# A hybrid GLA and mLSTM layer step: first norm, gate turn and denominator copies moved in the order, and sample keys zeroed by ScalarE's scale column

## The chip, the cores and the metric

The kernel runs on all 8 cores of one Trainium2 chip. Each core works alone, with no traffic between cores. The metric is the device time in microseconds of the slowest core. The engines are named as the profile names them: PE is TensorE's matmul (PEld its weight load), DVE is VectorE, ACT is ScalarE, POOL is GpSimd, SP is SyncE, whose queue issues most of the loads.

## The reference

One layer of a streaming encoder, for a prompt of 1024 frames and 8 running streams of 16 frames, at a model width of 1024, in float32:

```
h   = RMSNorm(x);  p = h @ w_in
o_A = GLA(p_A)     4 heads, state S_t = diag(a_t) S_{t-1} + k_t^T v_t
o_B = mLSTM(p_B)   4 heads, C_t = f C_{t-1} + i k_t^T v_t, n_t likewise,
                   h_t = (q_t C_t) / max(|q_t . n_t|, e^{-m_t}), stabilised by a running max m
x   = x + concat(o_A, o_B) @ w_out
x   = x + (gelu(causal dwconv3(x' W_g)) * (x' W_u)) @ W_d,   x' = RMSNorm(x)
y   = RMSNorm(x)
```

It gives y for the prompt and for the streams, and the new states of both (S, C, n, m, and the last rows of the convolution).

## The kernel before, in words

Each core owns 128 frames of the prompt and one stream. Its window has T = 146 columns: 16 sample frames, 2 frames of halo, 128 own frames. The 896 frames ahead of the window are a prefix in 7 tiles of 128; a core computes of them only what the states at its window's start need (keys, values and gates).

Every weight unit (128 columns of a matrix, 512 KB) and every prompt tile comes through a ring of 8 slots that SP's queue fills in the order of `STREAM`; a slot is loaded again when its last reader is done. The function `schedule` gives one list of steps, and every engine goes through this list and issues its share of each step, so the list is the order of each engine's own queue. Every instruction of VectorE and ScalarE waits for the one before it (`Counted`). Engines wait for each other by semaphores. Small results of TensorE go to a few banks of PSUM handed out in turn (`Ring`); a bank's next user waits until its owner has emptied it.

The stages that the change touches, in order of time:

**First stage, first norm.** GpSimd multiplies the prompt tiles by the norm's gain (L400); for each, ScalarE rounds a high half (`xp`, L827) and VectorE subtracts it to get the low half (L1063). TensorE multiplies a tile and the weights in three products of the halves per 128 rows (`pre`, L539 to L541). Group 0 has 280 columns and 7 blocks, one for each tile; two banks take turns, so block i+2 waits until ScalarE has emptied block i (L842 to L845). `norm1` is the window's first norm: one product spreads the sum of squares (`spread_sum`, L548), VectorE adds epsilon and takes the reciprocal (L1075, L1076), ScalarE takes the root (L808). VectorE waits for the root in the same step, and the evacuations of the window's projections need it (`rstd1`).

**Second stage, gate turn.** After group 0 ScalarE squares the prefix tiles and VectorE scales the gates (`prefix_rstd`, L1093, L1094). TensorE turns the scaled gates (`gates_turned`, L562), ScalarE copies them out of PSUM (L860), and `decay_z` (L569) uses the copy. Between these steps stand blocks of group 1 (256 columns, emptied at L848) and the splitting of further weights (`split`, L823 on ScalarE, L1058 on VectorE), which waits for their load.

**Third stage, u and the keys.** TensorE sums u over the 7 prefix tiles (`u_`, L616 to L618). For each, ScalarE converts the tile (`xu`, L907), GpSimd subtracts the low half (L427), and TensorE uses both; the step `("xu", i + 2)` follows `("u", i)` in the list. Between them TensorE turns values and keys (`turn`, `turn_late`, `turn_gk`), and ScalarE copies them out of PSUM; the mLSTM keys get a scale for each row (`colq1`, L957; `colq2`, L969). The 16 sample rows must leave the prompt's keys: in `turn_late` and `turn_gk` VectorE copies them to `mk_s` and `gk_s` (L1292, L1297) and writes zeros over them (L1293, L1298). `prefix_over` (L1267) spreads the normalisers to `nrep` for the denominators (L1275), which are used much later by `mixed_m`. `rows_spread` (L1304 to L1306) empties the spread row weights; `key_query` (L680) takes the next turn of those banks. `u_turned` (L1395) empties u.

Of the kernel before, what the change touches and what calls it, by code (L numbers as in the profile page):

```python
# [16 lines left out]
F32 = mybir.dt.float32  # L17
# [11 lines left out]
LB = 16  # L29
# [10 lines left out]
H = 4  # L40
# [54 lines left out]
def schedule():  # L95
# [34 lines left out]
    o += [("u_turned",)] + scores[0:4]  # L130
# [26 lines left out]
class Ring:  # L157
# [13 lines left out]
    def bank(self, name):  # L171
        return self.banks[self.at[name]]
# [12 lines left out]
MISC_OWNER = {"norm1": "dve", "gates_turned": "act", "decay_z": "dve", "suffix": "act", "total": "dve", "largest": "dve",  # L185
# [46 lines left out]
def build(nc, a, o):  # L232
# [5 lines left out]
    with ExitStack() as top:  # L238
# [10 lines left out]
        with nc.sbuf_tensor("ring_lo", [P, SLOTS, D], F32R) as ring_lo:  # L249
# [21 lines left out]
                                  ("colq1", [2 * H], F32), ("colq2", [2 * H], F32), ("den", [T], F32)])  # L271
# [193 lines left out]
        def _(pe):  # L465
# [85 lines left out]
            def norm1():  # L551
                pe.wait_ge(sem("ones_set"), 3)
                pe.wait_ge(sem("squares1"), 3)
                spread_sum(("norm1",), xsq[:, 0, :])
# [183 lines left out]
            def state_g(p):  # L738
                b = begin(("state_g", p))
                pe.wait_ge(sem("gk_turned"), 1)  # L740
                pe.wait_ge(sem("gv_turned"), 2)
                pe.wait_ge(sem("gk_zeroed"), 1)
                sides = ((0, P, "gk1", "gv1"), (0, T2, "gk2", "gv2"), (DV, LB, "gk_s", "gv1"))
                for n, (at, rows, keys, values) in enumerate(sides):
                    for e in range(2):
                        u = pe.matmul(b[e * DK:(e + 1) * DK, at:at + DV], nat[keys][0:rows, p, e * DK:(e + 1) * DK],
                                      nat[values][0:rows, 2 * p + e, 0:DV], start=n == 0, stop=n > 0, skip_group_check=True)
                end(u)

            def state_m(h):  # L750
                b = begin(("state_m", h))
                pe.wait_ge(sem("mk_turned"), 1)
                pe.wait_ge(sem("mk_zeroed"), 1)
# [16 lines left out]
            steps = {"mm": mm, "pre": pre, "norm1": norm1, "gates_turned": gates_turned, "decay_z": decay_z, "suffix": suffix,  # L770
# [26 lines left out]
        def _(act):  # L797
# [153 lines left out]
            def turn(x):  # L951
                wait_filled(act, ("turn", x))
                src = bank(("turn", x)).rearrange("p (h d) -> p h d", h=H)
                if x == "mk":
                    act.wait_ge(sem("misc_taken_dve"), misc.taken(("row_columns",)))
                    for h in range(H):
                        S(act.activation(nat["mk1"][:, h, :], src[:, h, :], ACT.Copy, scale=nat["colq1"][:, H + h:H + h + 1]),  # L957
                          "mk_scaled")
# [60 lines left out]
            def conv(f):  # L1019
                act.wait_ge(sem("convolved"), f + 1)  # L1020
                if f >= 2:
# [8 lines left out]
                     "norm1": lambda: root(rstd1[:, :]), "prefix_rstd": lambda: root(std[:, :]),  # L1030
# [9 lines left out]
        def _(dve):  # L1040
# [31 lines left out]
            def norm(x, out):  # L1072
# [3 lines left out]
                V(dve.reciprocal(out, out), "to_root")  # L1076
                await_root()

            def norm1():
                norm(("norm1",), rstd1[:, :])  # L1080
# [186 lines left out]
            def prefix_over():  # L1267
# [161 lines left out]
            steps = {"window": window, "split": split, "xp": xp, "norm1": norm1, "prefix_rstd": prefix_rstd, "decay_z": decay_z,  # L1429
                     "decay_logs": decay_logs, "suffix": suffix, "total": total, "largest": largest, "largest_spread": largest_spread,  # L1430
                     "prefix_end": prefix_end, "evac": evac, "window_gates": window_gates, "window_rows": window_rows, "decay_w": decay_w,
                     "decay_window": decay_window, "level_keys": level_keys, "level_queries": level_queries, "prefix_over": prefix_over, "u_turned": u_turned, "sigmoid": sigmoid, "row_columns": row_columns,
                     "turn_late": turn_late, "turn_gk": turn_gk, "rows_spread": rows_spread, "weights": weights, "key_query": key_query,
# [105 lines left out]
```

## Time and profile before

| | us |
|---|---|
| median of 3 runs | 429.34 (427.77 to 430.66) |
| the profiled execution | 427.47 |
| its span, core 1, the slowest | 425.6 |
| spans of the 8 cores | 420.6 to 425.6 |
| PE busy | 403.6 (95%) |
| DVE busy | 203.7 (48%) |
| ACT busy | 123.7 (29%) |
| POOL busy | 67.8 (16%) |

The profile is of one execution, on its slowest core. A span runs from a core's first to its last instruction. The granted clock is the share of TensorE's full speed that the chip granted in a stretch; it has two levels, 2.4 GHz and 1.2 GHz, so a mean of 0.8 tells that part of the stretch ran at half speed. A number in brackets behind an instruction is the time that its engine stood idle ahead of it, with what ended that.

### The profile page before, as it was taken

The numbers are of one execution on the slowest core, as the hardware profiler recorded it, in microseconds if no ns is written. First come the engines' busy times: TensorE is split into PE (matmuls) and PEld (weight loads), VectorE is DVE, ScalarE is ACT, GpSimd is POOL, SyncE is SP. The second block draws the span as 40 slices with busy tenths as digits, with TensorE's granted clock in tenths as the row PEclk, the third lists the DMA queues.
The fourth block names the chain that finished last, engine by engine and source line by source line (L and its number), as shares of the span: only waits on it lengthen the run. The fifth ranks groups of instructions, "written<-read, shape, count | busy, mean of one in ns | idle before, by whom it ended". The sixth has DMA issues, their size and how long they took to land.

```text
span 425.6 us, 7781 instructions; the slowest of 8 cores (420.6 to 425.6 us)
## 1 busy us (share of the span) xinstructions
PE 403.6 (95%) x3102; PEld 388.5 (91%) x3102; DVE 203.7 (48%) x443; ACT 123.7 (29%) x242; POOL 67.8 (16%) x61
## 2 busy tenths in 40 slices
PE   1989989999999999989999999999999999999991
PEld 1989989999999999979889978999999999999991
DVE  1775245354356026995646474546545545510003
ACT  2445861842355541543010221112000000021111
POOL 1995000002000029651000000040000000000000
PEclk9989999999999999998999995999999999999998
DMA  7987494300302018332443132299988888855921
GB/s 198 338 262 167 160 244 161 99 2 0 100 2 74 28 32 270 105 117 82 149 150 100 50 105 94 59 279 291 330 273 264 272 254 272 261 200 210 298 87 56
DMA packets 20217, 69.09 MB, mean 162 GB/s; under 512 B 2706, under 2 KB 3510, under 8 KB 20182
## 3 DMA queue, kind: packets, MB, share of 16 engines
q1 hardware_dynamic: 18918, 66.77, 49.3%
q0 software_dynamic: 688, 1.22, 1.5%
q10 hardware_dynamic: 576, 0.61, 0.7%
q8 instruction: 25, 0.41, 0.4%
q14 instruction: 10, 0.08, 0.1%
HBM read 67.16 MB, written 1.43 MB: 161 GB/s over the span
## 4 chain that ended last, share of the span: by engine, by line
PE 83%; DVE 9%; DMA 3%; POOL 3%; ACT 1%; issue 1%; ACTq 0%; DVEq 0%; POOLq 0%; SPq 0%
PE banks L513 35%; PE banks L498 10%; PE banks L539 7%; PE banks L540 7%; PE banks L541 7%; DMA xw<-in_xw 2%; DVE m_qx L1263 2%; POOL ring L400 2%; PE banks L524 1%; DVE m_qx L1264 1%; PE banks L696 1%; DMA ring<-in_xn 1%; POOL a_ks L394 1%; PE banks L630 1%; PE banks L714 1%
## 5 line engine op out<-in xcount | busy, mean ns | idle before, releaser
L513 PE MATMUL banks<-hw,ring 128*128 128x146 f32 x1168 | 152.3, 291 | 9.2 <-DMA ring<-in_w 9.2
L513 PEld LDWEIGHTS banks<-hw,ring 128*128 128x128 f32 x1168 | 149.6, 193 | 9.3 <-DMA ring<-in_w 9.2
L539 PE MATMUL banks<-p_w_hi,p_hT_hi 128*128 128x256 f32 (+1 forms) x280 | 82.0, 293 | 1.8 <-ACT p_gt L845 1.8
L540 PE MATMUL banks<-p_w_lo,p_hT_hi 128*128 128x256 f32 (+1 forms) x280 | 80.0, 286 | 0.0
L541 PE MATMUL banks<-p_w_hi,p_hT_lo 128*128 128x256 f32 (+1 forms) x280 | 79.7, 285 | 0.0
L539 PEld LDWEIGHTS banks<-p_w_hi,p_hT_hi 128*128 128x128 f32 x280 | 53.4, 191 | 2.3 <-ACT p_gt L845 2.0
L540 PEld LDWEIGHTS banks<-p_w_lo,p_hT_hi 128*128 128x128 f32 x280 | 53.4, 191 | 0.2
L541 PEld LDWEIGHTS banks<-p_w_hi,p_hT_lo 128*128 128x128 f32 x280 | 53.4, 191 | 0.0
L498 PE MATMUL banks<-f_hid,ring 128*128 128x146 f32 x352 | 44.0, 287 | 0.0
L498 PEld LDWEIGHTS banks<-f_hid,ring 128*128 128x128 f32 x352 | 43.9, 189 | 0.0
L1023 ACT ACTIVATE f_ge<-f_c 128x146 f32<-128x146 f32 x22 | 7.2, 325 | 71.8 <-DVE f_c L1410 71.8
L1188 DVE TENSOR_TENSOR xw<-banks,xw 128x146 f32<-128x146 f32 x8 | 2.5, 310 | 40.2 <-PE banks L498 40.2
L427 POOL TENSOR_TENSOR ring_lo<-ring,i_x 128x1024 fp32r<-128x1024 f32 x7 | 18.4, 2627 | 8.9 <-ACT i_x L907 8.8
L1058 DVE TENSOR_TENSOR p_w_lo<-ring,p_w_hi 128x1024 fp32r<-128x1024 f32 (+2 forms) x12 | 15.3, 1272 | 8.1 <-ACT p_w_hi L823 7.9
L1183 DVE TENSOR_TENSOR f_g<-banks,f_rstd 128x146 f32<-128x146 f32 x22 | 6.8, 310 | 25.7 <-PE banks L513 25.6
L616 PE MATMUL banks<-i_kg,i_x 128*128 128x256 f32 x56 | 17.6, 315 | 0.0
L853 ACT ACTIVATE a_ks<-banks,wsr 128x128 f32<-128x128 f32 x28 | 10.3, 368 | 25.0 <-PE banks L541 24.5
L1410 DVE SCALAR_TENSOR_TENSOR f_c<-f_g,taps,f_c 128x146 f32<-128x146 f32 x44 | 16.3, 371 | 1.6
L617 PE MATMUL banks<-l_kg,i_x 128*128 128x256 f32 x56 | 16.4, 293 | 0.0
L618 PE MATMUL banks<-i_kg,ring_lo 128*128 128x256 f32 x56 | 16.4, 293 | 0.0
L1063 DVE TENSOR_TENSOR p_hT_lo<-ring,p_hT_hi 128x1024 fp32r<-128x1024 f32 x7 | 13.4, 1912 | 6.0 <-ACT p_hT_hi L827 5.9
L400 POOL TENSOR_TENSOR ring<-ring,cols 128x1024 f32<-128x1024 f32 x7 | 16.0, 2322 | 0.1
(320 smaller groups left out, 499.0 us busy)
## 6 DMA issues: line engine op xcount, KB each, us to landing
ring<-in_w SPq DMA_DIRECT2D x103, 512.0 KB, 5.4
ring<-in_xn SPq DMA_DIRECT2D x14, 512.0 KB, 5.4
ring<-in_xp SPq DMA_DIRECT2D x7, 512.0 KB, 10.2
m_masks<-in_masks SPq DMA_DIRECT2D x1, 657.0 KB
xw<-in_xw SPq DMA_DIRECT2D x1, 292.0 KB, 3.7
xw<-in_xw ACTq DMA_DIRECT2D x1, 292.0 KB, 8.2
out_y<-f_y SPq DMA_DIRECT2D x2, 146.0 KB, 2.7
out_y<-f_y ACTq DMA_DIRECT2D x2, 146.0 KB, 2.9
```

The source lines that it names most:

```text
L400: pool.tensor_tensor(x, x, cols[:, K_N1:K_N1 + KD].unsqueeze(2).to_broadcast([P, KD, P]), ALU.mult).then_inc(sem("x_gained"), 1)
L427: G(pool.tensor_tensor(ring_lo[:, n, :], ring[:, n, :], hi["x"][:, i % 2, :].bitcast(F32), ALU.subtract), "xu_lo")
L498: u = pe.matmul(out, ring[:, slot_of(("w", JOB["down0"] + n // 8)), n % 8 * P:(n % 8 + 1) * P], ff["hid"][:, f, :], start=f == 0, stop=f = ...
L513: u = pe.matmul(out, ring[:, slot_of(("w", j)), k * P:(k + 1) * P], mov[:, k, :], start=n == 0, stop=n == KD - 1)
L539: pe.matmul(out, x_hi, w_hi, start=k == 0, stop=False)
L540: pe.matmul(out, x_hi, w_lo, start=False, stop=False)
L541: u = pe.matmul(out, x_lo, w_hi, start=False, stop=k == KD - 1)
L616: pe.matmul(to, x_hi, kg_hi, start=i == 0 and k % 2 == 0, stop=False, skip_group_check=True)
L617: pe.matmul(to, x_hi, kg_lo, start=False, stop=False, skip_group_check=True)
L618: u = pe.matmul(to, x_lo[:, at], kg_hi, start=False, stop=i == NP - 1, skip_group_check=True)
L1058: V(dve.tensor_tensor(lo, src, hi.bitcast(F32), ALU.subtract), "w_lo" if n == len(parts) - 1 else None)
L1410: V(dve.scalar_tensor_tensor(out=c, in0=g[:, f, j:j + T], scalar=taps[:, f, j:j + 1], in1=c, op0=ALU.mult, op1=ALU.add), "convolved" if j ...
```

## The change

Three groups of steps are moved, and one is done by another engine.

- `norm1` is cut in two. TensorE's part is now the step `spread1`, in the place where it was. VectorE's add and reciprocal (`norm1`) stand one prompt tile later, and the root with VectorE's wait for it (`root1`) stands after ScalarE's emptying of blocks 0 to 2. The evacuations that need the root move behind it.
- The two `gates_turned` stand behind the splitting of mv3 and behind block 2 of group 1.
- The copies to `nrep` become a step of their own, `denominators`, just ahead of `u_turned`.
- `row_columns` gets a copy of the sample rows' scales (`colq_s`), zeros the same rows of the scale column, and fills a column `prompt` of ones and zeros. ScalarE scales the keys by these columns, so that their sample rows come out as zero, and copies the sample rows from PSUM itself. VectorE's copies and zeroings of keys are gone.

```diff
-    o += [("xp", 0), ("mm", "gq0"), ("xp", 1), ("xp", 2), ("norm1",)] + pre(0, 0) + [("evac", "gk0"), ("xp", 3)] + pre(0, 1)
-    o += [("evac", "gk1"), ("xp", 4)] + pre(0, 2) + [("evac", "gate"), ("xp", 5)] + pre(0, 3) + [("xp", 6)] + pre(0, 4)
-    o += split("mv0") + pre(0, 5) + split("mv1") + pre(0, 6)
+    o += [("xp", 0), ("mm", "gq0"), ("spread1",), ("xp", 1), ("xp", 2)] + pre(0, 0) + [("xp", 3), ("norm1",)] + pre(0, 1) + [("xp", 4)]
+    o += pre(0, 2) + [("root1",), ("evac", "gk0"), ("xp", 5)] + pre(0, 3) + [("evac", "gk1"), ("xp", 6)] + pre(0, 4)
+    o += [("evac", "gate")] + split("mv0") + pre(0, 5) + split("mv1") + pre(0, 6)
...
-    o += [("prefix_rstd",)] + pre(1, 0) + split("mv2") + pre(1, 1) + [("gates_turned", 0), ("gates_turned", 1)]
-    o += split("mv3") + pre(1, 2)
+    o += [("prefix_rstd",)] + pre(1, 0) + split("mv2") + pre(1, 1)
+    o += split("mv3") + pre(1, 2) + [("gates_turned", 0), ("gates_turned", 1)]
...
-    o += [("u_turned",)] + scores[0:4]
+    o += [("denominators",), ("u_turned",)] + scores[0:4]
...
     (ScalarE, turn)
-                    act.wait_ge(sem("misc_taken_dve"), misc.taken(("row_columns",)))
+                    act.wait_ge(sem("columns_ready"), 4)
                     for h in range(H):
                         S(act.activation(nat["mk1"][:, h, :], src[:, h, :], ACT.Copy, scale=nat["colq1"][:, H + h:H + h + 1]))
+                    for h in range(H):
+                        S(act.activation(nat["mk_s"][0:LB, h, :], src[0:LB, h, :], ACT.Copy, scale=nat["colq_s"][0:LB, h:h + 1]))
...
     (ScalarE, turn_gk)
-                S(act.activation(nat["gk2"][0:T2, :, :], src[0:T2, 2:4, :], ACT.Copy), "gk_turned")
-                S(act.activation(nat["gk1"][:, :, :], src[:, 0:2, :], ACT.Copy), "gk_copied")
+                S(act.activation(nat["gk2"][0:T2, :, :], src[0:T2, 2:4, :], ACT.Copy))
+                S(act.activation(nat["gk1"][:, :, :], src[:, 0:2, :], ACT.Copy, scale=nat["prompt"][:, 0:1]))
+                S(act.activation(nat["gk_s"][0:LB, :, :], src[0:LB, 0:2, :], ACT.Copy), "gk_turned")
...
     (VectorE)
+            def denominators():
                 for n, c in enumerate(("C_p", "C_s")):
                     V(dve.tensor_copy(nat["nrep"][:, n, :, :], mx[c][:, :, DH:VX].to_broadcast([P, H, P])), "nrep_ready")
...
     (VectorE, row_columns)
                 V(dve.tensor_copy(nat["colq1"][:, :], bank(x)[:, 0:2 * H]))
+                V(dve.tensor_copy(nat["colq_s"][0:LB, :], bank(x)[0:LB, H:2 * H]), "columns_ready")
                 V(dve.tensor_copy(nat["colq2"][0:T2, :], bank(x)[0:T2, 2 * H:4 * H]), "misc_taken_dve")
-
-            def turn_late(x):
-                if x == "mk":
-
-                    dve.wait_ge(sem("mk_scaled"), H)
-                    V(dve.tensor_copy(nat["mk_s"][0:LB, :, :], nat["mk1"][0:LB, :, :]), None)
-                    V(dve.memset(nat["mk1"][0:LB, :, :], 0.0), "mk_zeroed")
-
-            def turn_gk():
-                dve.wait_ge(sem("gk_copied"), 1)
-                V(dve.tensor_copy(nat["gk_s"][0:LB, :, :], nat["gk1"][0:LB, :, :]))
-                V(dve.memset(nat["gk1"][0:LB, :, :], 0.0), "gk_zeroed")
+                V.tick("columns_ready")
+                V(dve.memset(nat["colq1"][0:LB, H:2 * H], 0.0), "columns_ready")
+                V(dve.memset(nat["prompt"][:, :], 1.0))
+                V(dve.memset(nat["prompt"][0:LB, :], 0.0), "columns_ready")
```

## Rows read from the trace of the kernel before

**Rows 1.** Spans of three cores: us from first to last instruction, mean granted clock.

```profile
core 1: 425.6 us, clock 0.971
core 3: 425.0 us, clock 0.968
core 7: 425.1 us, clock 0.972
```

**Rows 2.** TensorE's waits, core 1: waiting line, releaser, us in total, times, longest.

```profile
PE banks L539 <- ACT p_gt L845: 1.8, 1, 1.8
PE banks L680 <- DVE b_spread L1306: 1.4, 2, 1.0
PE banks L562 <- DVE p_gt L1094: 1.1, 1, 1.1
```

**Rows 3.** Windows, core 1: window, length, five engines' busy us, clock, DMA share, GB/s.

```profile
27.00:33.00 6.00, 4.35 (x22) 4.35 (x22) 3.79 (x5) 3.94 (x9) 6.00 (x6) 0.72 0.55 190
...
190.00:198.00 8.00, 6.83 (x41) 6.03 (x41) 5.66 (x19) 3.85 (x9) 2.37 (x1) 0.79 0.21 66
```

**Rows 4.** The same view of core 3, around its third wait.

```profile
190.00:198.00 8.00, 7.63 (x62) 7.01 (x61) 4.93 (x16) 2.93 (x8) 2.06 (x1) 1.00 0.31 110
```

**Rows 5.** TensorE's waits in core 7.

```profile
PE banks L539 <- DVE p_hT_lo L1063: 2.1, 1, 2.1
PE banks L562 <- DVE p_gt L1094: 2.0, 1, 2.0
```

**Rows 6.** Windows of core 7, around the gate turn.

```profile
56.00:64.00 8.00, 5.96 (x38) 5.78 (x38) 4.90 (x11) 4.56 (x9) 0.00 (x0) 0.79 1.01 305
```

**Rows 7.** Timeline of ScalarE, core 1, first stage: start, us, instruction, idle before.

```profile
27.43 0.33 ACT L808 ACTIVATE rstd<-rstd 128x146 f32<-128x146 f32 x1 [4.30 <-DVE rstd L1076]
...
33.65 0.39 ACT L842 ACTIVATE a_kg<-banks 128x256 f32<-128x256 f32 x1 [2.02 <-PE banks L541]
...
36.73 0.38 ACT L842 ACTIVATE a_kg<-banks 128x256 f32<-128x256 f32 x1 [1.18 <-PE banks L541]
```

**Rows 8.** Timeline of VectorE, core 1, first stage.

```profile
23.23 2.66 DVE L1063 TENSOR_TENSOR p_hT_lo<-ring,p_hT_hi 128x1024 fp32r<-128x1024 f32 x1 [0.18 <-ACT p_hT_hi L827]
...
26.27 1.07 DVE L1076 RECIPROCAL rstd<-rstd 128x146 f32<-128x146 f32 x1
```

**Rows 9.** Timeline of ScalarE, core 1, gate turn.

```profile
58.90 1.06 ACT L823 ACTIVATE p_w_hi<-ring 128x1024 fp32r<-128x1024 f32 x1 [1.97 <-DMA ring<-in_w]
...
60.41 1.21 ACT L860 ACTIVATE p_gtT<-banks 128x512 f32<-128x512 f32 x2
61.80 1.06 ACT L823 ACTIVATE p_w_hi<-ring 128x1024 fp32r<-128x1024 f32 x1 [0.18 <-ACT p_gtT L860]
```

**Rows 10.** Timeline of TensorE, core 1, first decay products.

```profile
62.30 1.03 PE L569 MATMUL banks<-wz,p_gtT 128*128 128x256 f32 x4
```

**Rows 11.** Timeline of ScalarE, core 1, keys of the third stage.

```profile
178.18 1.57 ACT L957 ACTIVATE b_mk<-banks,b_colq 128x128 f32<-128x128 f32 x4
179.87 1.53 ACT L969 ACTIVATE b_mk<-banks,b_colq 18x128 f32<-18x128 f32 x4
181.52 0.37 ACT L980 ACTIVATE b_gk<-banks 18x256 f32<-18x256 f32 x1
...
182.49 1.07 ACT L907 ACTIVATE i_x<-ring 128x1024 fp32r<-128x1024 f32 x1 [0.18 <-ACT b_gk L981]
```

**Rows 12.** Timeline of GpSimd, core 1, fifth tile of u.

```profile
183.70 2.39 POOL L427 TENSOR_TENSOR ring_lo<-ring,i_x 128x1024 fp32r<-128x1024 f32 x1 [2.35 <-ACT i_x L907]
```

**Rows 13.** Timeline of TensorE, core 1, start of the fifth block of u.

```profile
186.42 0.62 PE L616 MATMUL banks<-i_kg,i_x 128*128 128x256 f32 x1
```

**Rows 14.** Timeline of VectorE, core 1, third stage.

```profile
174.46 2.37 DVE L1275 COPY b_nrep<-m_C_p 128x512 f32<-128x512 f32 x1
...
183.84 2.53 DVE L1292 COPY b_mk_s<-b_mk 16x512 f32<-16x512 f32 x1
...
201.13 1.00 DVE L1395 TENSOR_SCALAR m_uT<-banks,cols 128x256 f32<-128x256 f32 x2 [2.40 <-PE banks L618]
```

More of the change, by code:

```diff
@@ L182, in taken @@
         return self.nth[self.at[name]] + 1
-MISC_OWNER = {"norm1": "dve", "gates_turned": "act", "decay_z": "dve", "suffix": "act", "total": "dve", "largest": "dve",
+MISC_OWNER = {"spread1": "dve", "gates_turned": "act", "decay_z": "dve", "suffix": "act", "total": "dve", "largest": "dve",
               "largest_spread": "dve", "decay_w": "dve", "prefix_c": "act", "prefix_s": "act", "turn": "act",
@@ L270, in build @@
                                   ("spread", [H, 2, T], F32), ("nrep", [2, H, P], F32),
-                                  ("colq1", [2 * H], F32), ("colq2", [2 * H], F32), ("den", [T], F32)])
+                                  ("colq1", [2 * H], F32), ("colq2", [2 * H], F32), ("colq_s", [H], F32), ("prompt", [1], F32), ("den", [T], F32)])
         assert nat.end <= kv.end - 4 * NP * GK
@@ L549, in spread_sum, with spread1 @@
                 end(u)
-            def norm1():
+            def spread1():
                 pe.wait_ge(sem("ones_set"), 3)
                 pe.wait_ge(sem("squares1"), 3)
-                spread_sum(("norm1",), xsq[:, 0, :])
+                spread_sum(("spread1",), xsq[:, 0, :])
             def gates_turned(part):
@@ L741, in state_g @@
                 pe.wait_ge(sem("gv_turned"), 2)
-                pe.wait_ge(sem("gk_zeroed"), 1)
                 sides = ((0, P, "gk1", "gv1"), (0, T2, "gk2", "gv2"), (DV, LB, "gk_s", "gv1"))
@@ L752, in state_m @@
                 pe.wait_ge(sem("mk_turned"), 1)
-                pe.wait_ge(sem("mk_zeroed"), 1)
                 pe.wait_ge(sem("nat_ones"), 2)
@@ L768, in norm3 @@
                 spread_sum(("norm3",), ff["acc"][:, 1, :], ff["sq"][:, KD - 1, :])
-            steps = {"mm": mm, "pre": pre, "norm1": norm1, "gates_turned": gates_turned, "decay_z": decay_z, "suffix": suffix,
+            steps = {"mm": mm, "pre": pre, "spread1": spread1, "gates_turned": gates_turned, "decay_z": decay_z, "suffix": suffix,
                      "total": total, "largest": largest, "largest_spread": largest_spread, "prefix_c": prefix_c, "u": u_,
@@ L954, in turn @@
                 if x == "mk":
-                    act.wait_ge(sem("misc_taken_dve"), misc.taken(("row_columns",)))
+                    act.wait_ge(sem("columns_ready"), 4)
                     for h in range(H):
-                        S(act.activation(nat["mk1"][:, h, :], src[:, h, :], ACT.Copy, scale=nat["colq1"][:, H + h:H + h + 1]),
-                          "mk_scaled")
+                        S(act.activation(nat["mk1"][:, h, :], src[:, h, :], ACT.Copy, scale=nat["colq1"][:, H + h:H + h + 1]))
+                    for h in range(H):
+                        S(act.activation(nat["mk_s"][0:LB, h, :], src[0:LB, h, :], ACT.Copy, scale=nat["colq_s"][0:LB, h:h + 1]))
                     S.tick("misc_taken_act")
@@ L1029, in _ @@
                      "mixed_g": mixed_g, "head_sum": head_sum, "head_root": head_root, "evac": evac, "conv": conv,
-                     "norm1": lambda: root(rstd1[:, :]), "prefix_rstd": lambda: root(std[:, :]),
+                     "root1": lambda: root(rstd1[:, :]), "prefix_rstd": lambda: root(std[:, :]),
                      "norm2": lambda: root(ff["rstd2"][:, :]), "norm3": lambda: root(ff["rstd3"][:, :])}
@@ L1070, in await_root, with inverse @@
                 dve.wait_ge(sem("rooted"), roots[0])
-            def norm(x, out):
+            def inverse(x, out):
                 wait_filled(dve, x)
@@ L1076, in norm, with root1 @@
                 V(dve.reciprocal(out, out), "to_root")
+            def norm(x, out):
+                inverse(x, out)
                 await_root()
             def norm1():
-                norm(("norm1",), rstd1[:, :])
+                inverse(("spread1",), rstd1[:, :])
+            def root1():
+                await_root()
             def prefix_rstd():
@@ L1427, in norm3 @@
                                         ff["rstd3"][:, :].unsqueeze(1).to_broadcast([P, KD // QUARTERS, T]), ALU.mult), "y_ready")
-            steps = {"window": window, "split": split, "xp": xp, "norm1": norm1, "prefix_rstd": prefix_rstd, "decay_z": decay_z,
+            steps = {"window": window, "split": split, "xp": xp, "norm1": norm1, "root1": root1, "prefix_rstd": prefix_rstd, "decay_z": decay_z,
                      "decay_logs": decay_logs, "suffix": suffix, "total": total, "largest": largest, "largest_spread": largest_spread,
                      "prefix_end": prefix_end, "evac": evac, "window_gates": window_gates, "window_rows": window_rows, "decay_w": decay_w,
-                     "decay_window": decay_window, "level_keys": level_keys, "level_queries": level_queries, "prefix_over": prefix_over, "u_turned": u_turned, "sigmoid": sigmoid, "row_columns": row_columns,
-                     "turn_late": turn_late, "turn_gk": turn_gk, "rows_spread": rows_spread, "weights": weights, "key_query": key_query,
+                     "decay_window": decay_window, "level_keys": level_keys, "level_queries": level_queries, "prefix_over": prefix_over, "denominators": denominators, "u_turned": u_turned, "sigmoid": sigmoid, "row_columns": row_columns,
+                     "rows_spread": rows_spread, "weights": weights, "key_query": key_query,
                      "score": score, "mixed_m": mixed_m, "head_sum": head_sum, "head_scale": head_scale, "state_out": state_out, "state_m": state_m,
```

## The prediction

> **What bounds the kernel now.** I read the spans of the cores first [rows 1]: the time is that of the slowest core, core 1 with 425.6 us, and cores 3 and 7 stand only 0.6 and 0.5 us behind it, so a gain in one core counts until the next one is last. The profiled execution took 427.47 us, 1.9 us over that span. The median of the three runs shown is 429.34, so it was one of the quicker ones; I make the sum against it and move the result up by those 1.9 us. Second, TensorE's waits in core 1 [rows 2]: after the start there are three of any size, 1.8 us (a block of the prefix projection waits for ScalarE to empty a bank), 1.1 us (the turning of the gates waits for VectorE's scaled gates) and 1.4 us in two pieces (the key-query products wait for VectorE's row spreads). Everything else that the other engines do lies beside TensorE. So a saving on VectorE or ScalarE is worth what it takes from these waits, and whatever new wait it makes comes off again. Third, the granted clock [rows 3]: it reads 0.72 over 6 us around the first wait and 0.79 over 8 us around the third. With levels of 2.4 and 1.2 GHz that is 6 x 0.28 x 2 = 3.4 us at 1.2 GHz, and again 8 x 0.21 x 2 = 3.4; each time half of it, 1.7 us, is lost. After the same third wait core 3 kept 1.00 [rows 4], while core 7 lost 1.7 us after its gate wait of 2.0 us [rows 5, 6]. A wait of 1.8 to 2.0 us thus brought the drop wherever I looked, one of 1.4 us only in some cores.
>
> **First norm.** Before, ScalarE stands at the root from 23.13 to 27.43 (4.30 us idle) while two finished prefix blocks wait to be emptied [rows 7]; VectorE's add, its reciprocal of 1.07 us and the root sit in between [rows 8]. The change puts the emptying of blocks 0, 1 and 2 ahead of the root. Block 0 is then empty about 0.8 us after its end, long before block 2 starts, and the 1.8 us wait goes, with it the clock drop: -1.8 -1.7 = -3.5 us. What must keep up is VectorE's low half of the prompt tiles: against GpSimd's multiplications one comes every 2.8 us (2.66 and 0.18 of idle time [rows 8]), and a block takes TensorE 3.08 us (36.73 less 33.65, the steady pace of the emptying [rows 7]). The add and the reciprocal, some 1.4 us, now stand between the fourth and fifth tile; the fifth tile is there by 25.89 + 2 x 2.84 + 1.4 = 33.0 at worst, a microsecond earlier where the reciprocal runs beside GpSimd, and TensorE wants it at 26.8 + 2 x 3.08 = 33.0 (26.8 is the end of its first two blocks: root at 27.76, some 0.85 for the emptying, less the 1.8 us of waiting). That just holds. The three evacuations that need the root come some 4 us later on VectorE, but their banks are wanted only after block 6, so nothing waits. ScalarE issues the same instructions. Bounds: 0 if the tiles come late, -3.5 otherwise; I take -3.5, in core 7 nothing, as its first stall, 2.1 us, came from the tiles themselves [rows 5].
>
> **Gate turn.** Third block of the second group first, then the turns: this block is about 2.8 us of work (3.08 x 256 / 280 columns), more than the 1.1 us wait, which goes. But the first decay product stood at 62.30 without a wait [rows 10] because ScalarE's copies of the turned gates (60.41, 1.21 us for two) lay under that block [rows 9]. Now ScalarE first does the weight split of the next unit (1.06 us), then empties the block (0.38, as in [rows 7]), then copies the gates (0.60), and TensorE has only the turns meanwhile. In core 1 it is free for that split at 60.41, so 60.41 + 1.06 + 0.38 + 0.60, with gaps some 62.6: TensorE gets to the decay product 0.3 us later than before. That is the early end. The late end: the split also needs its weights, which are only known to have landed by 61.80 [rows 9]; then it is 64.0, +1.7 us, and a wait long enough for a clock drop. I take +0.5, near the early end, since the split before it stopped for its own weights until 58.90 and the next 512 KB follow in the same queue. In core 7 the 2.0 us wait and its 1.7 us of clock go too, -3.7; the +0.5 comes back.
>
> **Keys and denominators.** VectorE loses the sample copies and zeroings (the first copy alone took 2.53 us) and, at this place, the spreading of the denominators (2.37 us for one of the two) [rows 14]. That is more than the 1.4 us that the key-query products wait for its row spreads, so this wait goes: -1.4. The denominators now run where VectorE waited 2.40 us ahead of its first column of u [rows 14]. Two copies of 512 columns are at most 2.0 us by the 1.00 us for two of 256 in that row, if GpSimd is not beside them, so they cost nothing; without that gap they would cost up to 2.0. The small column copy and three memsets on VectorE follow where the spreading stood, at 174.46, and even at 0.9 us apiece end before ScalarE asks for them at 178.18 [rows 11].
>
> ScalarE pays. Ahead of its conversion of the fifth prompt tile it now has four scaled copies of 16 rows (four of 18 rows took 1.53 us), one of 16x256 (the like took 0.37) and a scale column on another copy (about 0.1): 2.0 us more [rows 11]. This queue was packed: the conversion started at 182.49, 0.18 us after the last gk copy. GpSimd's subtraction followed at 183.70 and took 2.39 us, to 186.09 [rows 12], and the fifth block of u started on TensorE at 186.42 [rows 13], with 0.3 us to spare. So the conversion starts at 184.5, the subtraction ends at 188.1, and TensorE, ready at 186.42, waits about 1.8 us for it: a new wait in place of the removed one, +1.8 -1.4 = +0.4. Bounds: 0, if the copies are free, and 2.0 plus a drop. At 1.8 us the drop is likely in every core: 0 more in core 1, which had it, +1.7 in cores 3 and 7.
>
> By the Trainium skill (ScalarE: Activation LUTs, What ACT_TABLE_LOAD costs), back-to-back activations overlap by about 93 ns and a pointer operand adds about 93 ns; an estimate from its figures makes the additions 1.6 us and the new wait 1.4. The trace disagrees: four scaled copies in a row took 1.57 us, 0.39 each [rows 11], as each waits for the one before. I give that rule 1 in 20 (a part of the forecast's chance): the time would be 427.4.
>
> **Sum.** Core 1: -3.5 +0.5 +0.4 = -2.6, to 423.0. Core 3, with the same first two terms: -3.5 +0.5 +0.4 +1.7 = -0.9, to 424.1. Core 7: -3.7 +0.5 +0.4 +1.7 = -1.1, to 424.0. The slowest is then core 3, 1.5 us below 425.6; 429.34 - 1.5 = **427.8 us**. Around it lies about 1.3 us of scatter of the runs (427.77 to 430.66).
>
> **Rivals.** First, the new wait at the fifth block of u does not come, because the scaled 16-row copies are shorter than their 18-row likes or the conversion has slack that I don't see. For it: TensorE shows no wait there now. Against: 0.18 us and 0.3 us of slack against 2.0 us. Then core 3 loses 3.5 + 1.4 and gets 0.5 back, to 420.6, and the time is 429.34 - 5.0 = 424.3. Chance 0.20. Second, on the other side: the key columns come late. ScalarE now waits for VectorE's memsets, not only for the copies; if these SBUF writes are held by one GpSimd subtraction after another, as the copies were (2.53 us [rows 14]), the last can land behind the next one, and everything behind them on ScalarE, the conversion included, shifts by as much as a subtraction, 2.4 us [rows 12]; TensorE then waits over 4 us at the fifth block: 427.8 + 2.4 = 430.2. It decides from the point where the columns are ready after 178.15, where ScalarE turns to the keys. Against: VectorE is at these lines by 174.46, 3.7 us ahead. Chance 0.06. Third, the prefix tiles can't keep up and the first stall only moves: core 3 gets no 3.5, 427.8 + 3.5 = 431.3. For it: GpSimd and VectorE slow each other there, and the margin at the fifth tile is nil at worst. Against: 2.8 under 3.08 us. Chance 0.09. The forecast keeps 0.65.
>
> **Numbers.** The range runs from 423.0 (the first rival less some scatter) to 431.3 (the third). About 1% (4.3 us) is what a measurement of this kernel tells from no change. Faster than 425.0: 0.7 of the first rival and a twelfth of the forecast, 0.20. Slower than 433.6: the second and third with a clock drop on top, 0.06. The rest, 0.74, is within 1%.
>
> **What would show it.** In the profile after: no wait at the third prefix block and a granted clock of 1.00 there; a wait of TensorE of 1 to 2 us at the first decay product, named after ScalarE's copy of the gates; no wait at the key-query products; a wait of about 1.8 us at the fifth block of u for GpSimd's subtraction, and a lower clock behind it. If that last wait is missing, the first rival holds; if it is over 4 us, the second.

## The result, and the profile after

The changed kernel took **424.63 us** in the median of 4 runs (423.48 to 424.78), the kernel before 428.57 beside it (427.77 to 430.66). The ratio is 0.990, with a 95% interval from 0.986 to 0.993. The forecast was 427.8, 1.5 us less than before; it came out 3.9 us less, inside the range of 423.0 to 431.3 and just under the 425.0 below which it put a chance of 0.20, so not in its likeliest case (within 1%). The nearest number in the prediction is the first rival's 424.3, but that rival's condition, no new wait at the fifth block of u, did not hold in any core.

The spans of the profiled execution after (us from first to last instruction, mean granted clock), to be held against [rows 1]:

```profile
core 1: 421.8 us, clock 0.978
...
core 3: 414.1 us, clock 0.996
core 4: 422.8 us, clock 0.973
...
core 6: 423.0 us, clock 0.977
core 7: 421.4 us, clock 0.977
```

The slowest core is now core 6. Its waits of TensorE (waiting line, releaser, us in total, times, longest), to be held against [rows 2, 5]:

```profile
PE banks L513 <- DMA ring<-in_w: 8.8, 1, 8.8
PE banks L616 <- POOL ring_lo L427: 1.3, 1, 1.3
PE banks L569 <- ACTq L208: 1.3, 1, 1.3
PE banks L548 <- issue: 0.9, 1, 0.9
PE banks L539 <- DVE p_hT_lo L1063: 0.6, 1, 0.6
```

The first line is the wait for the first weights at the start, which stood there before too (9.2 us in core 1), as did the 0.9 at L548. The waits of before for L845, L1094 and L1306 are gone. Two have come: one before the first decay product (L569) and one before the fifth block of u (L616). The windows of the same core (window, length, busy us of five engines, granted clock, DMA share, GB/s) stand against [rows 3, 4]:

```profile
27.00:33.00 6.00, 6.00 (x49) 6.00 (x48) 5.46 (x6) 3.94 (x9) 6.00 (x3) 1.00 0.98 319
182.00:186.00 4.00, 2.68 (x14) 1.65 (x14) 2.39 (x7) 1.78 (x2) 3.06 (x2) 1.00 0.42 131
186.00:194.00 8.00, 8.00 (x66) 7.27 (x65) 4.07 (x9) 3.97 (x9) 4.10 (x2) 1.00 0.27 74
```

In the first stage TensorE is busy all through at a granted clock of 1.00, and behind the new wait of the third stage (182 to 186) the clock is 1.00 too. Both hold in all 8 cores.

A core's span has a part whose length is no matter of this change: from the first score to the end it took 220.8 to 227.0 us before and 218.9 to 226.6 after, by the clock that is granted there: from 240 to 280 us it is 0.83 in core 6 and 1.00 in core 3 of the kernel after. So I compare three stretches ahead of it, read from the first starts of L539, L569, L616 and L691 in each core: from the first prefix product to the first decay product, from there to the first product of u, and from there to the first score. Some sets of runs were granted less of the clock (a mean of 0.91 to 0.95 in a core against 0.96 to 1.00); there the stretches are compared among themselves, and a ratio stands only where it has an interval.

| kernel | prefix to decay | to first u | u to first score | third-stage wait |
|---|---|---|---|---|
| *full clock* | | | | |
| before | 41.0–42.9 | 107.4 | 29.7 or 31.2 | L680 1.4 |
| after | 37.6–38.5 | 107.7 | 29.5–29.6 | L616 1.3–1.4 |
| den_only | 41.0–42.4 | 107.4–107.6 | 28.0 | none |
| xu_first | 37.6–38.3 | 107.7 | 28.0 | none |
| keys_back_2 | 37.6–38.4 | 107.7 | 28.0 | none |
| copy_5 | 40.4–44.3 | 107.4–107.5 | 33.1–34.4 | L680 3.0–3.4 |
| *lower clock* | | | | |
| before_again | 41.2–45.4 (core 0: 37.9) | 108.6–110.0 | 28.0–28.8 | none |
| norm_only | 37.9–39.3 | 108.3–109.6 | 28.0–28.6 | none |
| gate_only | 40.0–43.2 | 108.5–109.5 | 28.0–28.6 | none |
| stage3_only | 40.4–42.6 | 108.3–109.4 | 29.6–30.3 | L616 1.4 |
| keys_back | 37.9–39.4 | 108.6–109.5 | 28.0–28.7 | none |
| after_again | 37.6–40.3 | 108.8–109.7 | 29.5–30.3 | L616 1.3–1.4 |
| xu_gate_first | 37.6–39.3 | 109.6–110.3 | 28.0–28.7 | none |
| copies_twice | 37.6–40.1 | 108.6–109.9 | 31.1–31.9 | L616 1.5, L674 1.1 |

Ranges are over the 8 cores. Core 0 of before_again started its prefix at 22.9 us in place of 19.0 to 21.7, with its tiles at hand. In the mean over the cores the change gave 41.7 - 38.1 = 3.6 us in the first stretch, cost 0.3 in the second, where no wait shows why, and gave 30.26 - 29.52 = 0.7 in the third: 4.0 us in all, beside 3.9 in the medians.

### The profile page after: what moved, and what is told of

Read it like the earlier page. It is cut to its first block, busy times and chain, and to the rows that moved or that the text cites. A ratio compares the mean times of both kernels' runs of the same rounds, so it can differ in the third digit from the quotient of the medians.

```text
span 423.0 us, 7779 instructions; the slowest of 8 cores (414.1 to 423.0 us)
## 1 busy us (share of the span) xinstructions
PE 400.6 (95%) x3102; PEld 384.9 (91%) x3102; DVE 200.6 (47%) x443; ACT 125.5 (30%) x247; POOL 69.1 (16%) x61
## 4 chain that ended last, share of the span: by engine, by line
PE 86%; DMA 4%; ACT 3%; POOL 2%; issue 2%; DVE 1%; ACTq 0%; DVEq 0%; POOLq 0%
PE banks L513 34%; PE banks L498 10%; PE banks L539 7%; PE banks L540 7%; PE banks L541 7%; DMA xw<-in_xw 2%; DMA ring<-in_w 2%; PE banks L603 1%; PE banks L524 1%; PE banks L616 1%; PE banks L696 1%; PE banks L617 1%; PE banks L618 1%; POOL a_ks L394 1%; PE banks L630 1%
## 5 line engine op out<-in xcount | busy, mean ns | idle before, releaser
L539 PE MATMUL banks<-p_w_hi,p_hT_hi 128*128 128x256 f32 (+1 forms) x280 | 81.2, 290 | 0.6 <-DVE p_hT_lo L1063 0.6
L539 PEld LDWEIGHTS banks<-p_w_hi,p_hT_hi 128*128 128x128 f32 x280 | 52.7, 188 | 1.1 <-issue 0.8
L400 POOL TENSOR_TENSOR ring<-ring,cols 128x1024 f32<-128x1024 f32 x7 | 18.0, 2601 | 0.1
L616 PE MATMUL banks<-i_kg,i_x 128*128 128x256 f32 x56 | 16.6, 297 | 1.3 <-POOL ring_lo L427 1.3
L1063 DVE TENSOR_TENSOR p_hT_lo<-ring,p_hT_hi 128x1024 fp32r<-128x1024 f32 x7 | 14.4, 2056 | 2.4 <-ACT p_hT_hi L825 2.3
```

The lines of the kernel that those rows point to most:

```text
L400: pool.tensor_tensor(x, x, cols[:, K_N1:K_N1 + KD].unsqueeze(2).to_broadcast([P, KD, P]), ALU.mult).then_inc(sem("x_gained"), 1)
L539: pe.matmul(out, x_hi, w_hi, start=k == 0, stop=False)
L616: pe.matmul(to, x_hi, kg_hi, start=i == 0 and k % 2 == 0, stop=False, skip_group_check=True)
```

## The experiments

**The parts alone**, in one set with the kernel before at 451.10 us. norm_only is the kernel before with the first of the three hunks below, gate_only with the second; stage3_only has the denominators and the keys, without these two; keys_back is the changed kernel with VectorE's `turn_late` (the third hunk) and `turn_gk` put back and ScalarE's copies of the sample rows taken out.

```diff
-    ... ("xp", 2), ("norm1",)] + pre(0, 0) + [("evac", "gk0"), ("xp", 3)] + pre(0, 1)
+    ... ("xp", 2)] + pre(0, 0) + [("xp", 3), ("norm1",)] + pre(0, 1) + [("xp", 4)] + pre(0, 2) + [("root1",), ...
...
-    split("mv2") + pre(1, 1) + [("gates_turned", 0), ("gates_turned", 1)] + split("mv3") + pre(1, 2)
+    split("mv2") + pre(1, 1) + split("mv3") + pre(1, 2) + [("gates_turned", 0), ("gates_turned", 1)]
...
+                    V(dve.tensor_copy(nat["mk_s"][0:LB, :, :], nat["mk1"][0:LB, :, :]), None)
+                    V(dve.memset(nat["mk1"][0:LB, :, :], 0.0), "mk_zeroed")
```

> The kernel before with the first norm alone moved (gate turn, denominators and key copies as before). Theory: most of the gain is here: the 1.8 us wait at the third prefix block goes, the granted clock reads 1.00 over 27 to 33 us, and the time from the first prefix product to the first decay product falls from 41.0 to 42.9 us by about 3.5; in all some 425.0 us, ratio 0.992. Rival, that the gain of the change comes from the third stage: under 1 us here, ratio 0.998 or more.

Measured: 448.21 us (447.12 to 454.19). First stretch 38.5 in the mean against 41.3 in stage3_only, which has the old first norm: the first norm alone gives 2.8 us here, and the wait for L845 is gone in all 8 cores.

> The kernel before with the gate turn alone moved. Theory: the wait of 0.2 to 2.0 us for the scaled gates goes and a wait of 0.5 to 1.3 us for ScalarE's copy behind the weight split takes its place; 0 to +0.5 us in most cores, a gain only in a core that had waited 2 us; ratio 0.998 to 1.001. Rival, that this move is worth its removed wait: 1.1 us faster, ratio 0.997 or less, and no wait at the first decay product.

Measured: 451.02 us (450.02 to 454.87). First stretch 41.4 against 41.3 in stage3_only: nothing. The wait at L562 turns into one at L569, 0.4 to 0.9 us.

> The kernel before with the third stage alone changed (denominators later, sample rows by ScalarE). Theory: the wait at the key-query products goes and TensorE stands 1.8 us later at the fifth block of u, so u and the first score stay 29.5 to 29.7 us apart in cores whose clock had not dropped, 1.5 us less in cores where it had; ratio 0.998 to 1.000. Rival, that the third stage carries the gain: 2 us or more faster, ratio 0.995 or less.

Measured: 452.77 us in the median. The third stretch is 1.6 us longer than in norm_only and gate_only. Core 4's waits of TensorE from 160 to 205 us:

```profile
PE banks L616 <- POOL ring_lo L427: 1.4, 1, 1.4
```

That is the price of the keys on ScalarE. But norm_only and gate_only, with the third stage of before, show no wait at L680 at all, where [rows 2] had 1.4 us. In this set there was nothing for this part of the change to remove.

> The changed kernel with the sample rows copied and zeroed by VectorE as before (first norm, gate turn and denominators stay moved). Theory: moving the denominators alone frees VectorE by 2.8 us, enough for the key-query products, and without ScalarE's 2.0 us the fifth block of u does not wait either: u to first score in 27.9 us against 29.5, so 1.6 us faster than the changed kernel, near 423 us, ratio 0.986. Rival, that VectorE's copies hold the row spreads still: the wait of 1.4 us at the key-query products is back, and the time is that of the changed kernel, ratio 0.990.

Measured: 448.27 us in the median, with 28.0 to 28.7 in the third stretch and no wait there. As norm_only has none there either, this does not yet tell the theory from its rival; keys_back_2 below does. The first stretch is 0.4 us longer than norm_only's, so the gate turn costs that or nothing.

**Why the old wait was missing.** The kernels before and after once more, and two variants of after, beside each other in a set with a lower clock.

> The kernel before as it is, for its third stage. Theory (the wait there is a matter of phase: it comes when a VectorE copy of the denominators or of the sample keys falls beside a GpSimd tile and is held to 2.3 to 2.6 us; a TensorE that ran at a lower clock ahead of the stage lets VectorE lead and the copies fall free): in a core whose clock was 1.00 all through the second stage the wait before the scaled keys is 1.4 us and first product of u to first score 29.7 or 31.2 us; in a core whose clock was lowered there it is absent, with 28.0 to 28.6 us and copies of 0.43 us. Rival (the wait belongs to this kernel's order, whatever the phase): 1.4 us and at least 29.4 us in every core.

Measured: 451.87 and 452.32 us, and no wait at L680 in any of the 8 cores, all of which ran at a lower clock ahead of the stage (0.87 from 158 to 166 us in core 4). VectorE in core 4:

```profile
173.27 0.43 DVE L1275 COPY b_nrep<-m_C_p 128x512 f32<-128x512 f32 x1
173.73 0.43 DVE L1275 COPY b_nrep<-m_C_s 128x512 f32<-128x512 f32 x1
...
182.65 0.41 DVE L1292 COPY b_mk_s<-b_mk 16x512 f32<-16x512 f32 x1
```

GpSimd's tiles in the same core:

```profile
174.16 2.42 POOL L427 TENSOR_TENSOR ring_lo<-ring,i_x 128x1024 fp32r<-128x1024 f32 x1 [3.30 <-ACT i_x L907]
...
183.74 2.39 POOL L427 TENSOR_TENSOR ring_lo<-ring,i_x 128x1024 fp32r<-128x1024 f32 x1 [2.97 <-ACT i_x L907]
```

The same two copies took 2.37 and 2.53 us in [rows 14]. Here each starts ahead of a GpSimd tile and is free; there the key copy starts at 183.84, 0.14 us behind the tile's start at 183.70 [rows 12], and ends just behind that tile. So the wait does not belong to the order in every case, and the runs fit the theory of phase; its half for cores at full clock this set could not test. One held copy does not make the wait: in this same core the copy of the prompt keys behind these was held (2.53 us), and TensorE did not wait.

> The changed kernel as it is. Theory (the first norm gives 3, the gate turn nothing net, and the keys on ScalarE cost 1.6 us wherever the kernel before has no wait in its third stage): first prefix product to first decay product 37.6 to 38.9 us, first product of u to first score 29.5 to 30.2 us in every core, with one wait of 1.3 to 1.4 us before the fifth block of u and the granted clock 1.00 behind it. Beside a kernel before that has its own third-stage wait (29.7 or 31.2 us there) the time is 3 to 4 us lower, ratio 0.991; beside one that has none (28.0 to 28.6 us) it is 1.4 us lower, ratio 0.997. Rival (the third stage is even, as the prediction's sum had it): 3 to 4 us lower, 0.991 to 0.993, on any chip.

Measured: 450.68 us, ratio 1.0005 (0.998 to 1.003). The stretches came as the theory said (third 29.5 to 30.3, one wait of 1.3 to 1.4), but for a first one of 37.6 to 40.3, which a lower clock inside it made up to 1.4 us longer than expected. The gain ahead of the first score is 178.9 - 178.0 = 0.9 us in the mean of the cores (2.7 in the first stretch, less 0.2 in the second and 1.6 in the third), which the interval can't tell from none. The theory's ratio of 0.997 lies just outside the interval, and the rival's 3 to 4 us are out.

> The changed kernel with the four copies of the sample keys' rows issued twice (the same result written again), 1.5 us more of ScalarE ahead of the fifth tile's conversion. Theory (the clock falls when a wait is long enough, and 1.3 to 1.4 us was too short): the wait before the fifth block of u is 2.8 to 2.9 us, the granted clock falls to 0.6 to 0.8 over 4 us behind it in most cores, and first product of u to first score is 32.5 to 33 us there. Rival (one wait's length does not settle it; it also fell after two waits of 1.0 and 0.4 us in three cores of the kernel before): the clock stays at 1.00 in half of the cores or more, where that stretch is 31.0 to 31.2 us.

```diff
+                    for h in range(H):
+                        S(act.activation(nat["mk_s"][0:LB, h, :], src[0:LB, h, :], ACT.Copy, scale=nat["colq_s"][0:LB, h:h + 1]))
```

Measured: 452.62 and 476.78 us. The wait did not grow to 2.8 us but came in two pieces. Core 4:

```profile
PE banks L616 <- POOL ring_lo L427: 1.5, 1, 1.5
PE banks L674 <- ACTq L208: 1.1, 1, 1.1
```

The clock stayed at 1.00 behind them in all 8 cores, and the third stretch is 31.1 to 31.2 where it started at full clock: the rival's numbers. The theory's one long wait was not made here. ScalarE's added 1.5 us shows in full on TensorE.

> The changed kernel with two places of the order moved: the conversion of u's fifth tile stands ahead of the late keys' copies (the turns of the late model keys and of the prompt keys behind the third block of u), and the gates' turn ahead of the weight split. Theory (each new wait is ScalarE's queue order and nothing else): no wait before the fifth block of u, first product of u to first score 28.0 to 28.6 us (1.5 less than the changed kernel), no wait before the first decay product (0.5 to 1.3 us less); time 2.0 to 2.8 us below the changed kernel. Rival (the late copies are then late for TensorE's next banks or for the scores, or the split of the fourth value tile is late): the waits come back under another line and the time stays within 0.5 us of the changed kernel.

```diff
-    o += split("mv3") + pre(1, 2) + [("gates_turned", 0), ("gates_turned", 1)]
+    o += pre(1, 2) + [("gates_turned", 0), ("gates_turned", 1)] + split("mv3")
...
-    ... + u(1) + [("turn", "mk"), ("turn_late", "mk"), ("turn_gk",)]
-    o += u(2) + [("rows_spread", h) for h in range(2)] + ...
+    ... + u(1) + [("turn", "mk")]
+    o += u(2) + [("turn_late", "mk"), ("turn_gk",)] + [("rows_spread", h) for h in range(2)] + ...
```

Measured: 449.51 us, ratio 0.998 (0.996 to 1.001), 1.2 us below after_again. One half went as the theory said: no wait at L616, and the third stretch 1.6 us shorter. The other half failed: the wait at L569 stays at 0.4 to 0.6 us and a second of 0.3 follows it, so the first stretch loses only 0.3 us and the second grows by 0.8. What else is in these 0.8 us I have not found.

**Settled at full clock.** These ran beside the kernel before at 428.66 us (den_only: at 429.31).

> The kernel before with VectorE's copy of the sample keys' rows issued five times in place of once (the same values), 4 x 0.42 = 1.7 us more of VectorE's own work. In the last profile of the kernel before that copy started 12.9 to 13.3 us behind the first product of u, free (0.42 us), and GpSimd's next tile at 14.0 to 14.9 us. Theory (phase: a VectorE copy that starts while a GpSimd tile runs ends with it): in cores whose clock had been lowered ahead of the stage, one of the five copies or the prompt keys' copy behind them starts inside that tile and is held to 2.3 us or more, the next falls beside the following tile, and the scaled keys wait 1.4 us, so first product of u to first score is 29.4 us or more (28.0 to 28.9 without the extra copies). Rival (only the added work counts): the rows' spreads start 1.7 us later, at 18.7 us, still 1.3 us ahead of where they stood in the kernel before with its wait (20.05 us), no wait, 28.0 to 28.9 us. In cores at full clock ahead of the stage both expect the wait.

```diff
-                    V(dve.tensor_copy(nat["mk_s"][0:LB, :, :], nat["mk1"][0:LB, :, :]), None)
+                    for n in range(5):
+                        V(dve.tensor_copy(nat["mk_s"][0:LB, :, :], nat["mk1"][0:LB, :, :]), None)
```

Measured: 431.95 and 444.85 us. The clock was full ahead of the stage, for which both sides expected a wait, so the run does not tell them apart as it was meant to. It shows the size. VectorE in core 2, and below it TensorE's windows of the same core:

```profile
183.48 6.50 DVE L1293 COPY b_mk_s<-b_mk 16x512 f32<-16x512 f32 x5
```

```profile
188.00:192.00 4.00, 1.40 (x12) 1.19 (x10) 3.53 (x9) 1.06 (x1) 2.09 (x2) 1.00 0.39 125
192.00:200.00 8.00, 7.59 (x37) 6.69 (x37) 4.88 (x15) 2.90 (x8) 1.14 (x1) 0.57 0.01 3
```

Five copies took 6.50 us where 5 x 0.42 = 2.1 were work: they ran into two GpSimd tiles. TensorE waited 3.0 us in one piece, and here the clock fell in all 8 cores (0.57 over 8 us in this one).

> The kernel before with one thing changed: the two denominator copies stand behind the last block of u instead of ahead of the row columns. Theory (they alone put VectorE out of phase: 0.43 us each when free, but the first is held to 2.4 us beside GpSimd's tile, and the keys' copies then fall beside the tile after): no wait before the scaled keys in any core, first product of u to first score 28.0 us where the clock is 1.00 ahead of it, against 29.7 or 31.2 in the kernel before; the first stage keeps its waits (40.5 to 43 us to the first decay product); time 1.7 us or more below the kernel before at full clock, nothing where the clock is lowered. Rival (the first norm and the gate turn shifted the phase, as all three were there in the kernels without the wait): the wait of 1.4 us stays, 29.4 us or more.

```diff
-    o += [("u_turned",)] + scores[0:4]
+    o += [("denominators",), ("u_turned",)] + scores[0:4]
```

Measured: 426.37 us, ratio 0.9925 (0.9895 to 0.9955). The first stage keeps its waits and the third stretch is 28.0 in every core. VectorE in core 0:

```profile
182.46 0.42 DVE L1294 COPY b_mk_s<-b_mk 16x512 f32<-16x512 f32 x1
183.04 0.48 DVE L1295 MEMSET b_mk<- 16x512 f32 x1 [0.16 <-DVE b_mk_s L1294]
183.56 0.28 DVE L1299 COPY b_gk_s<-b_gk 16x256 f32<-16x256 f32 x1
```

VectorE still makes all of its key copies, and the one of L1294 is free in all 8 cores (0.41 to 0.42 us). In core 2 the copy of L1299 behind it is held (2.53 us), and TensorE does not wait even so. So moving the denominators removes the wait of 1.4 us alone; the rival, that the first norm or the gate turn had shifted the phase, is out. The kernel before was not profiled beside this run; its wait is that of [rows 2].

> The changed kernel with the turns of the late model keys and the prompt keys behind the third block of u, so that ScalarE converts u's fifth tile ahead of their copies; the gates' turn as in the changed kernel. Theory (the fifth tile's wait was queue order on ScalarE alone): no wait before the fifth block of u, first product of u to first score 28.0 to 28.6 us against 29.5 to 30.2, the stages before as in the changed kernel (37.6 to 40.3 and 109 to 109.7 us where the clock is lowered), and the time 1.6 us below the changed kernel: ratio to the kernel before 0.996 to 0.997 where that has no third-stage wait, 0.987 where it has. Rival (the stages' gains are lost again in the scores and the sparse stage behind them, whose length differs by up to 8 us from core to core): the stage shortens and the ratio is no lower than the 1.0005 of the changed kernel.

The edit is the second hunk of xu_gate_first. Measured: 422.62 us, ratio 0.986 (0.981 to 0.991). No wait at L616. ScalarE in core 7:

```profile
175.69 1.53 ACT L957 ACTIVATE b_mk_s<-banks,b_colq_s 16x128 f32<-16x128 f32 x4
177.40 1.06 ACT L905 ACTIVATE i_x<-ring 128x1024 fp32r<-128x1024 f32 x1 [0.17 <-ACT b_mk_s L957]
178.49 1.53 ACT L968 ACTIVATE b_mk<-banks,b_colq 18x128 f32<-18x128 f32 x4
```

The conversion stands ahead of the 18-row copies and those of the prompt keys, and all the copies that the change gave to ScalarE then cost TensorE nothing in this stage. The rival, that the gain is lost again behind the first score, is out too.

> Once more the changed kernel with the keys copied and zeroed by VectorE as before (norm, gate turn and late denominators kept), beside the kernel above on one chip. Theory (what the keys on ScalarE cost is the fifth tile's wait and nothing else): third stage 28.0 to 28.6 us as in the kernel above, time within 1 us of it. Rival (the copies of the keys on VectorE fall beside GpSimd's tiles often enough): the wait before the scaled keys comes back in some cores, 29.4 us and more there, and the time is 1 to 2 us above the kernel above.

Measured: 422.20 us, ratio 0.980 (0.974 to 0.987), third stretch 28.0 and no wait there in any core, though in core 0 the copy of the prompt keys is held (2.50 us). The intervals of xu_first and keys_back_2 overlap, so they are not told apart; each beats the changed kernel's third stretch by 1.6 us, and both are the versions to keep working from.

## Why the prediction was right or wrong, point by point

**First norm: right, but for a stall in core 7.** ScalarE, core 6, first stage after:

```profile
30.19 0.39 ACT L840 ACTIVATE a_kg<-banks 128x256 f32<-128x256 f32 x1 [1.14 <-PE banks L541]
...
31.03 0.33 ACT L806 ACTIVATE rstd<-rstd 128x146 f32<-128x146 f32 x1
```

The emptying stands ahead of the root, whose 4.30 us of idle time [rows 7] are gone, and VectorE's tiles kept up. With the gate's +0.5 the forecast was -3.0 in cores 1 and 3; to the first decay product they came 3.4 and 2.9 us sooner. Core 7 was put at -3.2 and gave 5.0: its stall of 2.1 us ahead of the first block [rows 5] had a lower clock behind it (0.79 over 8 us), which the prediction took as nothing, and the stall of 1.0 after had none. Whether that was the change or chance is not shown: in keys_back_2 core 7 had a stall of 2.3 us there and kept 1.00.

**Gate turn: the mechanism was right, the wait somewhat shorter.** ScalarE and TensorE, core 6:

```profile
56.93 1.06 ACT L821 ACTIVATE p_w_hi<-ring 128x1024 fp32r<-128x1024 f32 x1
58.02 0.39 ACT L846 ACTIVATE a_v<-banks 128x256 f32<-128x256 f32 x1
58.44 1.21 ACT L858 ACTIVATE p_gtT<-banks 128x512 f32<-128x512 f32 x2
```

```profile
59.13 0.48 PE L569 MATMUL banks<-wz,p_gtT 128*128 128x256 f32 x1 [1.25 <-ACTq L208]
```

Split, block, gate copies: the queue that the prediction wrote down, with a wait of 0.5 to 1.3 us in the 8 cores where 1 to 2 was put. The net of +0.5 was +0.4 or nothing in the runs of the parts.

**Keys on ScalarE: the delay was right, the term for the pair was not.** ScalarE, GpSimd and TensorE, core 6:

```profile
175.30 1.57 ACT L955 ACTIVATE b_mk<-banks,b_colq 128x128 f32<-128x128 f32 x4
176.90 1.53 ACT L957 ACTIVATE b_mk_s<-banks,b_colq_s 16x128 f32<-16x128 f32 x4
...
181.10 0.37 ACT L981 ACTIVATE b_gk_s<-banks 16x256 f32<-16x256 f32 x1
181.66 2.15 ACT L905 ACTIVATE i_x<-ring 128x1024 fp32r<-128x1024 f32 x2 [0.18 <-ACT b_gk_s L981]
```

```profile
182.86 4.83 POOL L427 TENSOR_TENSOR ring_lo<-ring,i_x 128x1024 fp32r<-128x1024 f32 x2 [5.03 <-ACT i_x L905]
```

```profile
182.41 1.63 PE L674 MATMUL banks<-e_rowb,ident 128*128 128x438 f32 x4
185.36 0.35 PE L616 MATMUL banks<-i_kg,i_x 128*128 128x256 f32 x1 [1.32 <-POOL ring_lo L427]
```

From the first scaled key to the conversion it is now 6.36 us; it was 182.49 - 178.18 = 4.31 [rows 11]. That is 2.05 us of additions against 2.0 in the sum. The estimate by the Trainium skill (ScalarE: Activation LUTs, What ACT_TABLE_LOAD costs), 1.6, was too low, as the trace before had said. The fifth block of u starts 18.5 us behind the first product of u in all 8 cores, where it was 16.7: 1.8 us later, the sum's number, of which the profile records 1.3 to 1.4 as idle time. The third stretch without any wait is 28.0 us, so the new wait costs 29.5 - 28.0 = 1.5 to 1.6 in the end. The old one cost 29.7 - 28.0 = 1.7, where its recorded idle time, which the sum took, was 1.4: the forecast of +0.4 for the pair was -0.2.

**Denominators and columns: right.** The columns are ready by 172.6, 2.7 us ahead of need, and the denominators lie free in the gap ahead of u's evacuation:

```profile
172.28 0.06 DVE L1297 MEMSET b_colq<- 16x4 f32 x1 [0.17 <-DVE b_colq L1295]
...
194.29 0.43 DVE L1283 COPY b_nrep<-m_C_p 128x512 f32<-128x512 f32 x1
194.75 0.43 DVE L1283 COPY b_nrep<-m_C_s 128x512 f32<-128x512 f32 x1
```

What the prediction did not see is that the copies' 2.37 us were 0.43 of work, and that their move alone already freed the key copies behind them.

**The clock behind the new wait: wrong.** This is the step that failed: "At 1.8 us the drop is likely in every core: 0 more in core 1, which had it, +1.7 in cores 3 and 7." No core had it; core 1's third stretch went from 31.2 to 29.5 us. Without that charge the sum has core 3 at 422.4, core 7 at 422.3 and core 1 (its drop taken off as well) at 421.3. The slowest would be 3.2 us below 425.6. The rest of the 3.9 us, 0.7, is of the size of the interval, and of the stretch behind the first score, which differs by up to 8 us from core to core. The sum had set a delay of 1.8 us beside recorded idle times of 1.8 to 2.0; recorded the same way, the new wait is 1.3 to 1.4. And the rule that I had drawn from [rows 3 to 6], a drop at 1.8 us and perhaps at 1.4, was too simple. The recorded idle times of 1.0 us and more ahead of the first score, and what followed, over all profiles:

| wait | cores with a lower clock behind it |
|---|---|
| 1.3 to 1.6 in one piece, L616 (in 8 cores another 1.1 ahead of it) | 0 of 32 |
| 1.0 to 1.8 in one piece, elsewhere | 0 of 47 |
| 1.0 and 0.4, L680 | 3 of 8 |
| 1.8 to 2.1 behind ScalarE's emptying, L539 | 25 of 43 |
| 1.8 to 2.3 ahead of the first prefix block, L539 | 4 of 8 |
| 1.9 to 2.1 ahead of the turned gates, L562 | 3 of 3 |
| 3.0, alone or with 0.4, L680 | 8 of 8 |

No wait in one piece that was shorter than 1.8 us had a lower clock behind it, so the new wait, as recorded, was one of those that never had. But 3 of 8 at 1.0 and 0.4 is not ordered by length, and what decides between 1.8 and 2.3 stays open. The size of a drop was right: 31.2 - 29.7 = 1.5 us against 1.7.

**Rivals.** The first fell, though the time came out near its number: the wait is in all 8 cores. The second and the third fell with the columns and the tiles.

## What to carry to other kernels

A duration in a trace is not the price of an instruction: ask what ran beside it, and look for the same form elsewhere. Two copies of 0.43 us of work, put where a neighbour held one and then the copies behind them, cost TensorE 1.7 us; moving these two was worth 0.75% by itself, while the larger rewrite that went with them, the keys on ScalarE, cost 1.6 us. When work moves to another engine, put the instruction that TensorE waits for ahead of it in that queue. And charge a lower clock behind a wait as a chance, counted over waits that were measured in the same way.

## What the runs showed of the hardware

- A VectorE copy from SBUF to SBUF that starts inside a GpSimd subtraction of 2.4 us is held until that ends. In the third stage of all profiles this befell each of the 54 copies of denominators and keys that started so: 1.8 to 2.7 us in place of 0.28 to 0.43, by how early in the tile they started. It goes the other way too: where a tile started inside VectorE's 1.37 us product of two operands in SBUF (`m_qx`), it took up to 3.56 us. The copies of columns out of PSUM (0.15 to 0.17) and the memsets (0.06) that ran inside a tile's 171.24 to 173.66 us (core 6 of after) were not held. The Trainium skill (SBUF — State Buffer, SBUF: two separate sides) says that the two engines share a pair of ports as an exclusive lock, which a GpSimd operation, or one of VectorE in a two-port mode or with two inputs in SBUF, holds for its whole instruction if it starts first; the traces agree.
- The same program can have a wait in one set of runs and lack it in another. With a granted clock of 0.81 to 0.92 over the 12 us ahead of the third stage, VectorE's denominators started 2.8 to 4.0 us behind the first product of u (24 cores of before_again, norm_only and gate_only), at 1.00 they started 4.7 to 4.8 us behind it (16 cores of before and copy_5), and GpSimd's next tile 4.4 to 4.8 us behind it in all of them. TensorE's wait at L680 stands in all 16 and in none of the 24. What lowers the clock ahead of the stage no run here shows; the sets of keys_back and keys_back_2, at a lower and at full clock, carry the same chip number.
